# A hybrid attention layer in FP32 pieces on one core: channel-major x, and 1/rms multiplied in where projection groups leave PSUM

## The chip, the cores and the metric

One core of one Trainium2 chip runs the whole layer. The metric is the device time of one execution in microseconds, as the median of the runs. Lower is better.

## The reference

The layer takes 288 tokens (256 of a prompt and 32 of a later chunk with 256 cached positions) of 2,048 channels. What matters here:

```python
def rmsnorm(x, g):
    xf = x * lax.rsqrt(jnp.mean(x * x, axis=-1, keepdims=True) + EPS)
    return xf * g

xn = rmsnorm(h, norm_g)
aq, ak, av, agate, iq, ik, iw, cq, ckv, kr, bgate, mg = split_proj(xn @ w_in)
# sparse attention A: indexer (iq, ik, iw), top-k, then aq, ak, av; gated by silu(agate)
# latent attention B: cq and ckv normed and projected up, kr the shared rotary key; gated by silu(bgate)
g = sigmoid(mg)
m = g[..., :D] * y_a + g[..., D:] * y_b
y = rmsnorm(h + m @ w_out, final_g)
```

`xn @ w_in` is linear in x, and 1/rms is one number per token, so it can be applied to x or to each column of the projection.

## The kernel before

Everything is FP32. A product of two FP32 matrices is made of three products of pieces on TensorE (`three`): each operand is split into a high piece (ScalarE, a cast to the type that TensorE takes at full rate) and the rest (VectorE, a subtraction). Activations stand with channels on partitions and 288 tokens in the free dimension.

**Steps and groups.** Weights come in steps: 128 partitions x 2,048 numbers, loaded by SyncE into one of four `raw` buffers, split by ScalarE (`split_hi`, line 803) into one of two `w_hi` buffers and by VectorE (`split_lo`, line 1105, in the attentions line 1340) into one of two `w_lo` buffers. Two steps make a group of `w_in`: 256 output columns as two tiles of 128 x 288 in a pair of PSUM banks, 48 products of TensorE to a step. The order of the groups is fixed: the small one (`ik`, `iw`, `kr`; `G_SMALL`), four of the indexer's queries (`G_IQ`), `ak`, `av`, four of `cq` and `ckv` (`G_CQ`), four of `aq` (`G_AQ`), four merge gates that fill TensorE during attention A (`G_FILL_A`), the latent's own projections, four merge gates during attention B (`G_FILL_B`), eight more (`G_MG`), eight of the silu gates (`G_GATE`). Then the outputs `y`, `w_out` and the last norm.

Each engine has its own program in a fixed order, written out by hand; semaphores count what is done. `step_done` counts steps that TensorE finished, `lo_done` splits, `pair_read` groups that were read out of PSUM. TensorE waits for `lo_done` of a step and, before it writes a pair of banks again, for `pair_read`. A step's `w_hi` may be overwritten when the step two before it is done.

**The start.** SyncE loads x as it lies in memory, tokens on partitions (`x_tok`). ScalarE and VectorE square and add it up, and VectorE makes 1/rms by a reciprocal of ScalarE's root and one refining step (`refine`), and from it a diagonal matrix `diag` per token tile. TensorE turns each of the 16 channel tiles by a product with `diag` (line 499), which multiplies 1/rms in. ScalarE (line 824) and VectorE (line 1138) read the turned tile from PSUM, multiply by `norm_g` and split it into `x_hi` and `x_lo`. The small group's products follow the turning by four tiles (`LAG`).

**Reading groups out.** ScalarE copies each finished group to SBUF: `to_stage` (line 836) for those that are rotated, line 886 for `cq` and `ckv`. For the gates it reads PSUM with the tanh itself (`merge_tanh`, line 952; `gate_tanh`, line 1024), and VectorE's `gated` (line 1400) reads the gate group a second time. VectorE rotates staged groups (`rotate`).

**The attentions.** Per unit u of rows, TensorE makes `scores(u + 1)`, turns the probabilities of u (line 624, waits `pn_ready`), and multiplies the values of u - 1; between units it works on a part of a merge group (`fill`). VectorE takes the row maximum (line 1301 or 1308), ScalarE the exponential (line 931), VectorE normalises (line 1317), ScalarE copies the turned probabilities (line 942). Every 16 parts of `fill` a step is finished, and `after` splits a later step: VectorE in two halves with the next row maximum between them; every 32 parts `after` also reads a finished merge group.

## Time and profile before

| | |
|---|---|
| runs | 919.01, 918.8, 913.64 us; median 918.8 |
| the profiled execution's own time | span 914.2 us, from its first to its last instruction; the time around the span isn't recorded |
| TensorE busy | 883.3 us (97%) |
| VectorE busy | 494.1 us (54%) |
| ScalarE busy | 352.3 us (39%) |
| first product | 13.40 us |
| DMA | 135.08 MB, mean 148 GB/s |

The profile is one execution on the chip. Busy time of TensorE is modelled, since its products overlap; how closely they follow one another is read from their starts. The chain that ended last is followed back from the last instruction to what released each.

### The profile page before, as it was taken

To read this page: it belongs to the slowest core of one execution; us is meant where nothing else is said; L and a number is where in the kernel's file an instruction comes from. 1 tells how busy PE (TensorE), PEld (TensorE's weight loads), DVE (VectorE), ACT (ScalarE), POOL (GpSimd) and SP (SyncE) were. 2 spreads that over 40 slices of the span, in tenths; PEclk is the share of its full clock that TensorE was granted. 3 is DMA by queue.
4 is the path that set the end of the run, shared out by engine and by line. 5 is a ranking of instruction groups with operands and counts; after the bars stand their busy time and mean duration, and the time that the engine had idled before them with its cause. 6 is when DMAs were issued, how large, how long until landed. Compare 5 with 4: busy or idle time off the path is not lost.

```text
span 914.2 us, 15326 instructions
## 1 busy us (share of the span) xinstructions
PE 883.3 (97%) x6398; PEld 856.1 (94%) x6398; DVE 494.1 (54%) x728; ACT 352.3 (39%) x451; POOL 20.7 (2%) x40
## 2 busy tenths in 40 slices
PE   4999999999999999999999999999999999999993
PEld 3899988999999999879999999999999999999993
DVE  4365685667986644244554343345556566644453
ACT  4333443434354555123334333243433323333542
POOL 3010000200000000000000000000000000000000
PEclk9999999999999999999999999999999999999997
DMA  9455422544454244212335555454555545584502
GB/s 302 143 173 180 143 92 93 187 152 155 139 166 127 76 168 138 92 47 92 108 94 169 162 159 177 145 184 145 176 161 162 179 148 173 187 291 152 171 0 103
DMA packets 123646, 135.08 MB, mean 148 GB/s; under 512 B 2592, under 2 KB 119376, under 8 KB 122896
## 3 DMA queue, kind: packets, MB, share of 16 engines
q1 hardware_dynamic: 121712, 127.41, 44.4%
q0 software_dynamic: 1888, 7.01, 2.2%
q8 instruction: 34, 0.56, 0.3%
q14 instruction: 12, 0.10, 0.0%
HBM read 130.72 MB, written 3.69 MB: 147 GB/s over the span
## 4 chain that ended last, share of the span: by engine, by line
PE 94%; DVE 3%; ACT 1%; DMA 1%; issue 1%; SPq 0%; DVEq 0%; ACTq 0%; PEldq 0%
PE ps L439 27%; PE ps L441 27%; PE ps L440 26%; PE ps L499 2%; PE ps L550 2%; PE ps L645 2%; PE ps L720 1%; DVE w_lo L1340 1%; PE ps L722 1%; PE ps L721 1%; ACT w_hi L803 1%; DMA x_tok<-in_x_prompt 1%; PE ps L612 1%; PE ps L624 1%; PE ps L613 1%; PE ps L778 1%
## 5 line engine op out<-in xcount | busy, mean ns | idle before, releaser
L439 PE MATMUL ps<-x_hi,w_hi 128*128 128x288 f32 x1504 | 453.3, 301 | 0.5 <-DVE w_lo L1340 0.5
L440 PE MATMUL ps<-x_lo,w_hi 128*128 128x288 f32 x1504 | 445.5, 296 | 0.0
L441 PE MATMUL ps<-x_hi,w_lo 128*128 128x288 f32 x1504 | 444.3, 295 | 0.0
L1105 DVE TENSOR_TENSOR w_lo<-raw,w_hi 128x2048 fp32r<-128x2048 f32 (+1 forms) x102 | 232.8, 2282 | 264.5 <-ACT w_hi L803 263.5
L803 ACT CAST w_hi<-raw 128x2048 fp32r<-128x2048 f32 (+1 forms) x118 | 223.6, 1895 | 389.2 <-PE ps L441 358.3
L439 PEld LDWEIGHTS ps<-x_hi,w_hi 128*128 128x128 f32 x1504 | 283.9, 189 | 4.3 <-issue 3.0
L441 PEld LDWEIGHTS ps<-x_hi,w_lo 128*128 128x128 f32 x1504 | 284.9, 189 | 0.0
L440 PEld LDWEIGHTS ps<-x_lo,w_hi 128*128 128x128 f32 x1504 | 284.4, 189 | 0.1
L441 PE MATMUL ps<-og_hi,w_lo 128*128 128x288 f32 x256 | 75.9, 296 | 0.0
L439 PE MATMUL ps<-og_hi,w_hi 128*128 128x288 f32 x256 | 75.7, 296 | 0.0
L440 PE MATMUL ps<-og_lo,w_hi 128*128 128x288 f32 x256 | 74.6, 292 | 0.0
L440 PEld LDWEIGHTS ps<-og_lo,w_hi 128*128 128x128 f32 x256 | 48.8, 191 | 0.0
L1340 DVE TENSOR_TENSOR w_lo<-raw,w_hi 128x1024 fp32r<-128x1024 f32 x32 | 38.7, 1221 | 18.3 <-ACT w_hi L803 18.3
L439 PEld LDWEIGHTS ps<-og_hi,w_hi 128*128 128x128 f32 x256 | 48.1, 188 | 0.0
L441 PEld LDWEIGHTS ps<-og_hi,w_lo 128*128 128x128 f32 x256 | 48.0, 187 | 0.0
L499 PE MATMUL ps<-diag,x_tok 128*128 128x128 f32 (+1 forms) x96 | 22.8, 375 | 13.4 <-DVE diag L1133 13.4
L499 PEld LDWEIGHTS ps<-diag,x_tok 128*128 128x128 f32 (+1 forms) x96 | 18.4, 258 | 17.4 <-DVE diag L1133 13.4
L942 ACT COPY probs_tb<-ps 128x256 f32<-128x256 f32 (+1 forms) x18 | 5.9, 326 | 41.8 <-PE ps L624 41.8
L1211 DVE SCALAR_TENSOR_TENSOR score<-relu_ring,iw_tok,score 128x128 f32<-128x128 f32 (+2 forms) x45 | 20.1, 447 | 1.7 <-ACT relu_ring L877 0.2
L439 PE MATMUL ps<-ckv_hi,w_hi 128*128 128x272 f32 x64 | 18.7, 292 | 1.1 <-PE ps L441 0.6
L550 PE MATMUL ps<-ik_t,iq_t 128*128 128x128 f32 (+2 forms) x96 | 19.5, 354 | 0.0
L441 PE MATMUL ps<-ckv_hi,w_lo 128*128 128x272 f32 x64 | 18.4, 288 | 0.0
(215 smaller groups left out, 725.9 us busy)
## 6 DMA issues: line engine op xcount, KB each, us to landing
raw<-in_w_in SPq DMA_DIRECT2D x76, 1024.0 KB, 5.2
raw<-in_w_out SPq DMA_DIRECT2D x16, 1024.0 KB, 5.5
raw<-in_w_o_a SPq DMA_DIRECT2D x8, 1024.0 KB, 5.4
raw<-in_w_o_b SPq DMA_DIRECT2D x8, 1024.0 KB, 5.4
raw<-in_w_uq SPq DMA_DIRECT2D x4, 768.0 KB, 4.5
x_tok<-in_x_prompt SPq DMA_DIRECT2D x2, 1024.0 KB, 6.7
raw<-in_w_in SPq DMA_DIRECT2D x4, 512.0 KB, 10.3
raw<-in_w_uk SPq DMA_DIRECT2D x2, 1024.0 KB, 5.1
```

Source lines behind the costliest of these rows:

```text
L439: nc.tensor.matmul(out, hi, x_h, start=first, stop=False)
L440: nc.tensor.matmul(out, hi, x_l, start=False, stop=False)
L441: return nc.tensor.matmul(out, lo, x_h, start=False, stop=last)
L499: last = nc.tensor.matmul(ps[:, 2 + k % 6, t0:t0 + n], x_tok[0:n, tt, k * P:(k + 1) * P], diag[0:n, tt, 0:n], start=True, stop=True)
L550: last = nc.tensor.matmul(ps[0:n, 4 + u % 4, j * nk:(j + 1) * nk], iq_t[:, h // 2, t0:t0 + n], ik_t[:, h % 2, k0:k0 + nk], start=True, sto ...
L612: nc.tensor.matmul(out, qn_t[:, hh, t0:t0 + n], kb_t[:, hh, k0:k0 + nk], start=True, stop=False)
L613: last = nc.tensor.matmul(out, qr_t[:, hh // 2, t0:t0 + n], kr_t[:, hh % 2, k0:k0 + nk], start=False, stop=True)
L645: last = nc.tensor.matmul(ps[:, 7, width * i:width * (i + 1)], v, probs_t[0:nk, u % 2, j, width * i:width * (i + 1)], start=j == 0, stop=j ...
L803: nc.scalar.copy(w_hi[:, step % 2, 0:n], raw[:, step % RAW, 0:n]).then_inc(hi_done, 1)
L1105: nc.vector.tensor_tensor(w_lo[:, step % 2, 0:n], raw[:, step % RAW, 0:n], w_hi[:, step % 2, 0:n].bitcast(F32), ALU.subtract).then_inc(lo_ ...
L1211: ins = nc.vector.scalar_tensor_tensor(out=s, in0=r, scalar=w, in1=s, op0=ALU.mult, op1=ALU.add)
L1340: ins = nc.vector.tensor_tensor(w_lo[:, step % 2, cols], raw[:, step % RAW, cols], w_hi[:, step % 2, cols].bitcast(F32), ALU.subtract)
```

## The change

The arrays `x_t` and `w_small` are laid out on the host: x with channels on partitions, and the small group's columns of `w_in` side by side. SyncE loads both in quarters of four channel tiles, by turns. ScalarE and VectorE split each quarter of weights and of x (times `norm_g`) from SBUF, and TensorE's small group begins with the first tile. No tile is turned.

1/rms is made beside it: ScalarE squares `x_t`, VectorE adds over the 16 tiles, TensorE adds over partitions by a product with ones behind the first indexer group, and VectorE and ScalarE make `x_rstd`, which stands on all partitions. Every group is read out of PSUM by VectorE, which multiplies by `x_rstd` (`scaled`); ScalarE's `to_stage` and copies go, and its tanh works in SBUF on what VectorE has read. The small group has banks of its own (4 and 5), so TensorE first waits for `pair_read` two groups on.

```diff
+        small = ps[:, 4:6, 0:NTOK]
         @block.sync
-            for tt, (t0, n) in enumerate(TOK):
-                src = d["x_sample"] if tt == 0 else d["x_prompt"][t0 - DEC:t0 - DEC + n, :]
-                sp.dma_start(x_tok[0:n, tt, :], src).then_inc(x_landed[tt], 16)
+            for q in range(4):
+                ks = slice(QUARTER * q, QUARTER * q + QUARTER)
+                dst = raw[:, q // 2, 1024 * (q % 2):1024 * (q % 2) + 1024].rearrange("p (k n) -> p k n", k=QUARTER)
+                sp.dma_start(dst, d["w_small"][:, ks, :]).then_inc(small_landed[q], 16)
+                sp.dma_start(x_t[:, ks, :], d["x_t"][:, ks, :]).then_inc(x_landed[q], 16)
...
         @block.gpsimd
-            pool.dma_start(ident[:], d["ident"]).then_inc(consts_landed, 16)
             pool.dma_start(norm_g[:], d["norm_g"]).then_inc(consts_landed, 16)
-            pool.wait_ge(x_landed[2], 16)
+            pool.wait_ge(x_landed[3], 16)
...
         @block.tensor
-                if group >= 2:
+                if group >= 3:
                     pe.wait_ge(pair_read, group - 1 + 2 * it)
...
-                        last = nc.tensor.matmul(ps[:, 2 + k % 6, t0:t0 + n], x_tok[0:n, tt, k * P:(k + 1) * P],
-                                                diag[0:n, tt, 0:n], start=True, stop=True)
...
+            for k in range(KD):
+                half, row_tile = k // KH, k % KH
+                if k % QUARTER == 0:
+                    pe.wait_ge(lo_piece, k // QUARTER + 1)
+                pe.wait_ge(xlo_done, k + 1)
...
+            w_in_group(G_IQ)
+            pe.wait_ge(ones_set, 1)
+            pe.wait_ge(xss_done, 1)
+            nc.tensor.matmul(ps[:, 6, 0:NTOK], ones[:], x_ss[:], start=True, stop=True).then_inc(xsum_ready, 1)
+            for g in range(G_IQ + 1, G_AK):
+                w_in_group(g)
...
         @block.scalar
+            act.wait_ge(consts_landed, 16)
+            for q in range(4):
+                cols = slice(1024 * (q % 2), 1024 * (q % 2) + 1024)
+                act.wait_ge(small_landed[q], 16)
+                nc.scalar.copy(w_hi[:, q // 2, cols], raw[:, q // 2, cols]).then_inc(hi_piece, 1)
+                act.wait_ge(x_landed[q], 16)
+                for k in range(QUARTER * q, QUARTER * q + QUARTER):
+                    nc.scalar.activation(x_hi[:, k, :], x_t[:, k, :], ACT.Copy,
+                                         scale=norm_g[:, k:k + 1]).then_inc(xhi_done, 1)
...
+            for half in range(2):
+                split_hi(2 + half)
+                ks = slice(KH * half, KH * half + KH)
+                nc.scalar.activation(x_sq[:, ks, :], x_t[:, ks, :], ACT.Square).then_inc(xsq_done, 1)
+            act.wait_ge(xvar_done, 1)
+            nc.scalar.activation(x_root[:], x_var[:], ACT.Sqrt).then_inc(xroot_done, 1)
+            act.wait_ge(pair_read, 1)
...
             def merge_tanh(group, it=0):
-                group_ready(group, it)
-                nc.scalar.activation(merge_g[:, bass.ds(it * 4 + merge_tile(group), 2), :], pair(group), ACT.Tanh,
-                                     scale=0.5).then_inc(pair_read, 1)
+                act.wait_ge(pair_read, group + 1 + 2 * it)
+                tiles = merge_g[:, bass.ds(it * 4 + merge_tile(group), 2), :]
+                nc.scalar.activation(tiles, tiles, ACT.Tanh, scale=0.5).then_inc(merge_done, 1)
...
         @block.vector
+            split_lo(2)
+            split_lo(3)
+            dve.wait_ge(xsq_done, 2)
+            nc.vector.tensor_reduce(x_ss[:], x_sq[:].rearrange("p k t -> p t k"), AX_X, ALU.add).then_inc(xss_done, 1)
+            dve.wait_ge(xsum_ready, 1)
+            nc.vector.tensor_scalar(x_var[:], ps[:, 6, 0:NTOK], 1.0 / D_MODEL, EPS, ALU.mult, ALU.add)\
+                .then_inc(xvar_done, 1)
+            dve.wait_ge(xroot_done, 1)
+            settled(nc.vector.reciprocal(x_rstd[:, 0, :], x_root[:]))
+            refine(x_rstd[:, 0, :], x_var[:], x_root[:])
...
+            def scaled(dst, src, group, it=0):
+                dve.wait_ge(step_done, steps_of(group) + 2 + RAW * it)
+                nc.vector.tensor_tensor(dst, src, x_rstd[:].broadcast_to([P, 2, NTOK]), ALU.mult).then_inc(pair_read, 1)
+
+            def merge_scaled(group, it=0):
+                scaled(merge_g[:, bass.ds(it * 4 + merge_tile(group), 2), :], pair(group), group, it)
...
             for g in range(G_IQ, G_AK):
                 for half in range(2):
                     split_lo(2 * g + 2 + half)
+                scaled(z_stage[:, g % 2, :, :], pair(g), g)
                 rotate(g, iq_t[:, 2 * (g - G_IQ):2 * (g - G_IQ) + 2, :], 1, SWAP_8)
...
+                if half == 1:
+                    dst = lat_tiles[:, 2 * (g - G_CQ):2 * (g - G_CQ) + 2, :] if g < G_AQ else z_stage[:, g % 2, :, :]
+                    scaled(dst, pair(g), g)
...
+                    if last and i % (4 * HALF_TILE) == 4 * HALF_TILE - 1:
+                        if group == G_FILL_A:
+                            dve.wait_ge(lat_lo, 2)
+                        merge_scaled(group + i // (4 * HALF_TILE))
...
+            def gate_scaled(group, it=0):
+                scaled(gate_x[:, group % 2, :, :], pair(group), group, it)
```

**VectorE around the first indexer group.** The rows of before begin with the split of step 3; the narrow rows after it are the small group's rotations, and the last row is the splits of steps 4 and 5.

```order
L1105 TENSOR_TENSOR w_lo<-raw,w_hi 128x2048
L1166 STREAM_SHUFFLE z_shuf<-z_stage 64x288
L1167 COPY ik_z<-z_stage 64x288
L1168 TENSOR_TENSOR z_cos<-z_stage,rope_sb 64x288
L1169 TENSOR_TENSOR z_shuf<-z_shuf,rope_sb 64x288
L1170 TENSOR_TENSOR ik_z<-z_cos,z_shuf 64x288
L1172 COPY ik_t<-ik_z 64x288 x2
L1173 TENSOR_TENSOR z_cos<-z_stage,rope_sb 64x288
L1175 TENSOR_TENSOR z_shuf<-kr_swap,rope_sb 64x288
L1179 TENSOR_TENSOR kr_t<-z_cos,z_shuf 64x288 x2
L1105 TENSOR_TENSOR w_lo<-raw,w_hi 128x2048 x2
```

In the changed kernel the splits of steps 2 and 3 stand first here (the rotations of the small group and the splits of steps 4 and 5 follow behind the last row shown):

```order
L1074 TENSOR_TENSOR w_lo<-raw,w_hi 128x2048 x2
L1101 TENSOR_REDUCE x_ss<-x_sq 128x288
L1103 TENSOR_SCALAR x_var<-ps 128x288
L1106 RECIPROCAL x_rstd<-x_root 128x288
L1079 TENSOR_TENSOR x_root<-x_rstd 128x288
L1080 TENSOR_TENSOR x_root<-x_root,x_var 128x288
L1081 TENSOR_SCALAR x_root<-x_root 128x288
L1082 TENSOR_TENSOR x_rstd<-x_rstd,x_root 128x288
L1117 TENSOR_TENSOR z_stage<-ps,x_rstd 128x576
```

The sum over tiles, the variance from TensorE's product, the reciprocal, `refine` and the reading of the small group now stand ahead of the rotations, and so ahead of the split of step 4.

**VectorE at a merge group in attention A.** First before: half a split, a row maximum, the other half, then the values of a unit and its normalising.

```order
L1340 TENSOR_TENSOR w_lo<-raw,w_hi 128x1024
L1301 ISA masked,mx<-ps,work 128x256
L1301 ISA mx 128x1
L1309 TENSOR_SCALAR neg_mx<-mx 128x1
L1340 TENSOR_TENSOR w_lo<-raw,w_hi 128x1024
L1329 COPY o_t<-ps 128x128
L1316 RECIPROCAL inv_p<-sum_p 128x1
L1317 TENSOR_SCALAR probs_a<-probs_a,inv_p 128x256
```

And in the changed kernel:

```order
L1320 TENSOR_TENSOR w_lo<-raw,w_hi 128x1024
L1281 ISA masked,small_t<-ps,work 128x256
L1281 ISA small_t 128x1
L1289 TENSOR_SCALAR small_t<-small_t 128x1
L1320 TENSOR_TENSOR w_lo<-raw,w_hi 128x1024
L1117 TENSOR_TENSOR merge_g<-ps,x_rstd 128x576
L1309 COPY o_t<-ps 128x128
L1296 RECIPROCAL small_t<-small_t 128x1
L1297 TENSOR_SCALAR probs_a<-probs_a,small_t 128x256
```

The reading of the merge group stands between the second half of the split and the normalising.

**ScalarE at the same place**, with the semaphores that each row waits for (`L942` and `L913` are the copies of turned probabilities, `L931` and `L902` the exponentials). Before:

```order
L931 ACTIVATE probs_a,sum_p<-masked,neg_mx 128x128 [waits pt_ready,neg_ready]
L803 CAST w_hi<-raw 128x2048 [waits step_done,raw_landed1]
L952 ACTIVATE merge_g<-ps 128x576 [waits step_done,lat_lo]
L942 COPY probs_ta<-ps 128x128 [waits o_ready,pt_ready]
L931 ACTIVATE probs_a,sum_p<-masked,neg_mx 128x256 [waits pt_ready,neg_ready]
```

And in the changed kernel:

```order
L902 ACTIVATE probs_a,small_t<-masked,small_t 128x128 [waits pt_ready,neg_ready]
L800 CAST w_hi<-raw 128x2048 [waits step_done,raw_landed1]
L924 ACTIVATE merge_g<-merge_g 128x576 [waits pair_read]
L913 COPY probs_ta<-ps 128x128 [waits o_ready,pt_ready]
L902 ACTIVATE probs_a,small_t<-masked,small_t 128x256 [waits pt_ready,neg_ready]
```

The tanh waits for VectorE's `pair_read` in place of TensorE's `step_done`; the copy and the exponential stay behind it.

## Rows read from the trace of the kernel before

**Rows 1.** The page's first part: busy us, share of the span, instructions
```profile
PE 883.3 (97%) x6398; PEld 856.1 (94%) x6398; DVE 494.1 (54%) x728; ACT 352.3 (39%) x451; POOL 20.7 (2%) x40
```

**Rows 2.** The chain that ended last, in order of time: start us, us, what
```profile
13.40 8.64 PE ps L499 x30
...
25.91 0.24 PE ps L439
...
34.40 0.13 PE ps L439
...
188.40 1.94 PE ps L570 x8
```

**Rows 3.** The timeline, ScalarE and VectorE: start us, us, instruction, [idle before]
```profile
63.66 1.91 ACT L803 CAST w_hi<-raw 128x2048 fp32r<-128x2048 f32 x1 [4.48 <-PE ps L441]
...
55.10 0.47 DVE L1166 STREAM_SHUFFLE z_shuf<-z_stage 64x288 f32<-64x288 f32 x1
...
55.94 0.45 DVE L1168 TENSOR_TENSOR z_cos<-z_stage,rope_sb 64x288 f32<-64x288 f32 x1
...
60.23 2.29 DVE L1105 TENSOR_TENSOR w_lo<-raw,w_hi 128x2048 fp32r<-128x2048 f32 x1
```

**Rows 4.** A DMA issue (KB, us to landing); windows of the first stretch
```profile
norm_g_sb<-in_norm_g POOLq DMA_DIRECT2D x1, 8.0 KB, 5.7
...
4.00:8.00 4.00, 0.00 (x0) 0.00 (x0) 2.29 (x2) 1.00 (x1) 0.00 (x0) 1.00 1.01 406
...
9.00:13.00 4.00, 0.00 (x0) 0.00 (x0) 2.94 (x11) 1.36 (x4) 3.31 (x5) 1.00 1.19 294
```

**Rows 5.** Windows: length, busy us of each engine, granted clock, DMA share, GB/s
```profile
416.30:419.70 3.40, 3.40 (x16) 3.40 (x15) 0.01 (x1) 0.00 (x0) 0.00 (x0) 0.50 0.00 0
...
904.50:914.00 9.50, 0.00 (x0) 0.00 (x0) 2.97 (x6) 2.19 (x2) 0.00 (x0) 0.50 0.68 248
```

**Rows 6.** The timeline: operations of the kind that the change adds
```profile
178.17 1.17 ACT L902 ACTIVATE sq_z<-lora_z 128x1152 f32<-128x1152 f32 x1
...
231.30 3.75 DVE L1268 RECIPROCAL lat_r<-lat_r 128x576 f32<-128x576 f32 x1
...
405.09 0.46 DVE L1308 TENSOR_REDUCE mx<-ps 128x1 f32<-128x288 f32 x1 [0.88 <-PE ps L613]
```

**Rows 7.** The timeline, VectorE: a split, and a reading of PSUM
```profile
500.98 2.29 DVE L1105 TENSOR_TENSOR w_lo<-raw,w_hi 128x2048 fp32r<-128x2048 f32 x1 [4.11 <-ACT w_hi L803]
...
631.14 0.75 DVE L1400 SCALAR_TENSOR_TENSOR gate_t<-gate_t,ps 128x576 f32<-128x576 f32 x1
```

**Rows 8.** The stretch of the aq groups: its window, and rows at its beginning
```profile
231.30:265.00 33.70, 33.69 (x257) 32.80 (x256) 32.89 (x43) 14.83 (x13) 1.61 (x3) 1.00 0.55 175
...
229.09 2.29 DVE L1105 TENSOR_TENSOR w_lo<-raw,w_hi 128x2048 fp32r<-128x2048 f32 x1 [4.06 <-ACT w_hi L803]
...
231.61 1.91 ACT L803 CAST w_hi<-raw 128x2048 fp32r<-128x2048 f32 x1 [2.55 <-PE ps L441]
```

**Rows 9.** First attention, 277 to 282: ScalarE's timeline, then the chain that ended last
```profile
277.38 0.64 ACT L952 ACTIVATE merge_g<-ps 128x576 f32<-128x576 f32 x1
...
279.30 0.51 ACT L931 ACTIVATE probs_a<-masked,neg_mx 128x256 f32<-128x256 f32 x1 [1.00 <-DVE neg_mx L1309]
...
279.27 1.13 DVE w_lo L1340
...
280.71 0.36 DVE probs_a L1317
...
281.12 0.44 PE ps L624 x2
```

**Rows 10.** End of attention A, a unit of B: timeline, then chain
```profile
329.35 2.36 DVE L1340 TENSOR_TENSOR w_lo<-raw,w_hi 128x1024 fp32r<-128x1024 f32 x2 [0.83 <-ACT w_hi L803]
...
434.44 0.35 DVE L1317 TENSOR_SCALAR probs_b<-probs_b,inv_p 128x256 f32<-128x256 f32 x1
...
435.85 0.22 PE ps L624 x2
```

More of the change, by code:

```diff
@@ L211, in row @@
             return (*made, start)
-        (x_hi, x_lo, raw, w_hi, w_lo, ident, ones, rope_tab, norm_g, lora_g, ss, var, root, rstd,
-         mx, neg_mx, sum_p, inv_p, o_base) = row(
+        (x_hi, x_lo, raw, w_hi, w_lo, ident, ones, rope_tab, norm_g, lora_g, small_t, x_rstd, o_base) = row(
             -(-nc.sbuf_base // 64) * 64,
@@ L217, in hybrid_layer @@
             ("w_hi", [P, 2, 2048], F32R), ("w_lo", [P, 2, 2048], F32R), ("ident_sb", [P, P]), ("ones", [P, P]),
-            ("rope_sb", [P, 6, NTOK]), ("norm_g_sb", [P, KD]), ("lora_g", [P, 2, KL]), ("ss", [P, 4]), ("var", [P, 4]), ("root", [P, 4]), ("rstd", [P, 4]), ("mx", [P, 2]),
-            ("neg_mx", [P, 2]), ("sum_p", [P, 2]), ("inv_p", [P, 2]))
+            ("rope_sb", [P, 6, NTOK]), ("norm_g_sb", [P, KD]), ("lora_g", [P, 2, KL]), ("small_t", [P, 24]),
+            ("x_rstd", [P, 1, NTOK]))
+        ss, var, root, rstd = (small_t[:, 4 * i:4 * i + 4] for i in range(4))
+        mx, neg_mx, sum_p, inv_p = (small_t[:, 16 + 2 * i:18 + 2 * i] for i in range(4))
         o_t, arena = at("o_t", [P, 16, NTOK], o_base)
@@ L1125, in _ @@
-            dve.wait_ge(ss_done, 1)
-            settled(nc.vector.tensor_tensor(ss[:, 2:3], ss[:, 2:3], ss[:, 3:4], ALU.add))
-            nc.vector.tensor_scalar(var[:, 0:3], ss[:, 0:3], 1.0 / D_MODEL, EPS, ALU.mult, ALU.add).then_inc(var_done, 1)
-            dve.wait_ge(root_done, 1)
-            settled(nc.vector.reciprocal(rstd[:, 0:3], root[:, 0:3]))
-            refine(rstd[:, 0:3], var[:, 0:3], root[:, 0:3])
-            dve.wait_ge(consts_landed, 32)
-            for tt in range(3):
-                last = nc.vector.tensor_scalar(diag[:, tt, :], ident[:], rstd[:, tt:tt + 1], None, ALU.mult)
@@ L1134, in _ @@
-            last.then_inc(diag_done, 1)
-            split_lo(0)
-            for k in range(KD):
-                dve.wait_ge(xhi_done, k + 1)
-                nc.vector.scalar_tensor_tensor(out=x_lo[:, k, :], in0=ps[:, 2 + k % 6, 0:NTOK], scalar=norm_g[:, k:k + 1],
-                                               in1=x_hi[:, k, :].bitcast(F32), op0=ALU.mult,
-                                               op1=ALU.subtract).then_inc(xlo_done, 1)
-                if k in SPLIT_AT:
-                    split_lo(SPLIT_AT[k])
+            dve.wait_ge(consts_landed, 16)
@@ new lines, in _ @@
+            for q in range(4):
+                cols = slice(1024 * (q % 2), 1024 * (q % 2) + 1024)
+                dve.wait_ge(hi_piece, q + 1)
+                nc.vector.tensor_tensor(w_lo[:, q // 2, cols], raw[:, q // 2, cols], w_hi[:, q // 2, cols].bitcast(F32),
+                                        ALU.subtract).then_inc(lo_piece, 1)
+                for k in range(QUARTER * q, QUARTER * q + QUARTER):
+                    dve.wait_ge(xhi_done, k + 1)
+                    nc.vector.scalar_tensor_tensor(out=x_lo[:, k, :], in0=x_t[:, k, :], scalar=norm_g[:, k:k + 1],
+                                                   in1=x_hi[:, k, :].bitcast(F32), op0=ALU.mult,
+                                                   op1=ALU.subtract).then_inc(xlo_done, 1)
@@ L1159, in rotate @@
                 dve.wait_ge(roped, roped_by(group))
-            split_lo(3)
+            scaled(z_stage[:, 0, :, :], small, G_SMALL)
             dve.wait_ge(halves_cleared, 4)
@@ L1387, in _ @@
                 split_lo(STEP_MG + 2 + half)
+            merge_scaled(G_MG)
             with dve.Fori(0, 3) as it:
-                for j in range(4):
-                    split_lo(STEP_MG + 4 + j, it)
+                for j in range(2, 4):
+                    for half in range(2):
+                        split_lo(STEP_MG + 2 * j + half, it)
+                    merge_scaled(G_MG + j - 1, it)
             for half in range(2):
                 split_lo(STEP_GATE + half)
+            merge_scaled(G_GATE - 1)
+            def gate_scaled(group, it=0):
+                scaled(gate_x[:, group % 2, :, :], pair(group), group, it)
             def gated(group, it=0):
@@ L1410, in gated_lo @@
                                         ALU.subtract).then_inc(gated_lo_done, 1)
-            for half in range(2):
-                split_lo(STEP_GATE + 2 + half)
+            split_lo(STEP_GATE + 2)
+            gate_scaled(G_GATE)
+            split_lo(STEP_GATE + 3)
             gated(G_GATE)
@@ L1422, in _ @@
             gated_lo(G_END - 2)
+            gate_scaled(G_END - 1)
             gated(G_END - 1)
```

143 lines of the change are left out of this document (46 added, 97 removed).

## Prediction

> **What bounds the kernel now.** I read the page first. TensorE is busy for 97% of the span [rows 1], so a change is worth what it adds to or takes from TensorE's idle time and products. The chain in order of time then shows the start: 30 products with the diagonal open TensorE's work at 13.40 and take 8.64 us, and a projection product goes out every 0.24 us; from 34.4 on every 0.13 us [rows 2]. That is 288 columns at 1.2 GHz, and then the upper level: TensorE works 21 us at half pace. ScalarE's rows date the first point after it: the cast that waits for the end of the first indexer group starts at 63.66 [rows 3]; there TensorE begins the second one, its step 4. Lastly the timeline of the attentions shows where VectorE and ScalarE already end the wait.
>
> **What the change removes.** 96 products with the diagonal, at both levels of the clock, the squares, the root and the diagonal ahead of them. The first projection product no longer waits for 1/rms.
>
> **The new start, step by step (estimates, us from the span's start).** The gain `norm_g` took 5.7 from issue to landing [rows 4]; issued first, at 1.3, it lands at 7.0. DMA moved 406 GB/s in rows of 8 KB, 294 in rows of 512 B [rows 4]; the new descriptors are 4 KB and 4.6 KB, so I take 400: the four pairs, 4.46 MB, are in by 14.6, the first by 6.4. By 294 the last lands near 18, and nothing below moves, since each quarter is in when VectorE comes to it. VectorE spends per quarter one `w_lo` of 1,024 (half of 2.29) and four `x_lo` (0.45, as the other 288-wide operation [rows 3]): 2.95. It starts at 8.0 behind ScalarE's first cast, so TensorE starts at 9.7 and the last `x_lo` is there at 19.9.
> TensorE has 96 products: 1.44 per k at 0.24, 0.80 at 0.133. How long it stays at the low level isn't shown for dense products from a cold start. Bounds: 3.4, the low stretch at 416.3, which dense products ended [rows 5]; 20.6, as now among products with the diagonal. I take 5.1, near the first, since only dense products run: 3.5 k by 14.8, 12.5 more by 24.8. Every microsecond longer costs 0.44 here. Bounds of the end: 24.0 and 31.7.
>
> **The wait it adds.** Behind the small projection TensorE has one indexer group: two halves of 6.4, to 37.6. In it ScalarE splits step 3 and squares (26.7 to 28.8; 1,152 columns took 1.17 [rows 6]), and VectorE reduces 4,608 elements, at 1.1 ns (2.29 for 2,048 [rows 3]) to 1.6 ns (0.46 for 288 [rows 6]): 5.1 to 7.4 us, ended between 34 and 36.5. The group hides it; strided at twice the lower price it would cost 1.6. Then the product with ones, 0.49 (a quarter of 1.94 [rows 2]). What follows is a chain with nothing else for TensorE, because `split_lo(4)`, which its next step waits for, stands behind all of it on VectorE: var 0.45, root on ScalarE 0.45, reciprocal 1.9 (half of 3.75 [rows 6]), four refining operations 1.8, `scaled` 0.75 (the 576-wide reading of PSUM on VectorE [rows 7]), the small projection's rotations 5.1 (55.10 to 60.23 [rows 3]) and `w_lo` 2.3. From 38.1, with 0.5 of handing over: 51.3. TensorE stands still for 13.2 us.
> Before, that step began at 63.6; gain 12.3. But after an idle stretch the clock is low: in the tail, with no product for 9.5 us, it was granted 0.50, as in the 3.4 us at 416.3 [rows 5]. At half pace 3.4 us lose 1.7; with 5.1 us, as above, 2.5 (bounds 1.7 and 10.3). The Trainium skill says the same ("TensorE: Matmul & The Clock Gate", section "Why this matters for your kernels": idle gaps between bursts of matmuls drop the clock back), and speaks against this change; without the drop the sum would be 2.5 lower, 918.4. The rows agree, so 2.5 stays. **Start: -9.8** (bounds: -11.4 with both low stretches short, +4.9 with both long).
>
> **What moves from ScalarE to VectorE.** 39 groups are now read from PSUM by VectorE, 0.75 each [rows 7], and ScalarE no longer reads the groups from PSUM (0.64, as its tanh from there [rows 9]). In the indexer, merge and gate loops VectorE idles between steps, 4.11 us ahead of the row of that kind [rows 7], so it costs nothing there; without that cover it would be 0.75 a group. Two places have no cover.
> *The four groups of aq.* VectorE is busy for 32.89 of 33.7 us [rows 8]. Its `w_lo` at 229.09 ends at 231.4 and TensorE's step begins with it: ScalarE's next cast waits for the step before until 231.61. Four `scaled` (order rows of the change) lie in the chain from there to the first row maximum. TensorE's own slack in it, read step by step, is 0.1, 0.8, 1.1, 0.7, 1.3, so 3.0 added on VectorE becomes **+2.4** (bounds 0.6 and 3.0).
> *The tanh in the attentions.* It was ScalarE's alone: split at 275.6, tanh 277.38, copy, exponential 279.30 [rows 9]. Now it waits for `merge_scaled`, which stands behind VectorE's row maximum and second half of `w_lo`, and the copy and the next exponential are queued behind it on ScalarE. In the trace that half ends at 280.40; add 0.75, tanh 0.64, copy 0.27, exponential with its read-out 0.7, normalise 0.5 and hand-overs: 283.2, where TensorE's transposes started at 281.12 right behind the normalised row [rows 9]. That is 2.1. The pattern comes three times in the first attention (slack 0, 0.2, 0): 6.2. At its end the q projection's third tile waits for the group that is read behind `w_lo` (329.35 + 2.36 [rows 10]) and 0.75, 1.2 later than it began. In the second attention one of three is like it, but the row was normalised at 434.8 and TensorE came at 435.85 [rows 10]: 1.1; one has 2 us of room, one loses 0.9. **+9.5** (bounds 3.5: only VectorE's 0.75 five times; 13: no slack anywhere).
> At the gates the reading comes ahead of the `w_lo` it used to follow: 0.
>
> **Sum.** -9.8 + 2.4 + 9.5 = +2.1. It is made on an execution with a span of 914.2; the runs took 913.6 to 919.0, median 918.8, and I carry the difference to the median: **921**. That is 0.2%; about 1% (9.2 us) is what a measurement of this kernel can tell from no change.
>
> **Rivals.**
> *The waits in the attentions are covered.* For it: TensorE had almost no stall there. Against it: the chain runs from VectorE to the transposes without a gap [rows 9]. Time: 918.8 - 9.8 + 2.4 = 911.4, and 909.0 if aq is covered too. 0.15.
> *The clock stays low as long as at the start now (slower).* 20.6 in place of 5.1 costs 6.9 at the first products and 7.8 behind the idle stretch: 935.6. It decides from 15.5 us more at the low level, both places together. For it: the 20.6 now; against it: rows 5 and the dense products. 0.12.
> *The stalls in the attentions drop the clock.* Five stalls of 1 to 2 us lie beside short products like those ahead of 416.3; a low stretch of 3.4 behind each costs 1.7: up to 8.5, 929.4; behind half of them 925. 0.20.
> *The start isn't shortened, since DMA sets it.* That would need the last quarter 4 us later than I have it, at 18.6; 294 GB/s gives 18. Under 0.03, in the forecast's range.
>
> **How the numbers follow.** The forecast keeps 0.53; its own range, from the bounds nearest the chosen values, is 916 to 925. 910 to 929 leaves out the second rival and the ends of the other two. Faster by over 1% needs the first rival in full and a little more: 0.10. Slower by over 1%: the second, and a third of the third, and some unknown: 0.20.
>
> **What would show it.** First product near 9.7; the distance 0.13 from about 15; small projection done near 25; one idle stretch of TensorE of about 13 us from 38, ended by `w_lo`, with low-level products behind it; second indexer group from 51. In the aq groups TensorE waits 2 to 3 us for `w_lo`. In the attentions waits of about 2 us for the normalised row, with ScalarE's tanh waiting for VectorE. Wrong if the idle stretch is under 8 us or the tanh's waits don't reach TensorE (then 911), or if low-level products last over 10 us (then over 928).

## The result, and the profile after

The changed kernel took 925.1 us (924.8 to 925.8), the kernel before beside it 916.2 (913.6 to 919.0): 1.0112 times as long, 95% interval 1.0082 to 1.0141. On a second chip it was 924.6 against 913.7, 1.0108 (1.0069 to 1.0148; beside the filled waits, below). So it is slower by 1.1%. The two profiled executions differ by 9.1 us (spans 923.3 and 914.2). Three single runs far off the others (4,367 us with the merge group read ahead, 4,868 with the filled waits, 1,449 of the kernel before) are left out of every comparison.

The page's first part (busy us, share, instructions) and its row of TensorE's clock in 40 slices:

```profile
PE 872.9 (95%) x6304; PEld 846.6 (92%) x6304; DVE 527.9 (57%) x761; ACT 345.4 (37%) x436; POOL 20.7 (2%) x40
...
PEclk9979999999999999999999999999999999999997
```

TensorE is busy for 10 us less than before [rows 1], in a span that is 9 us longer: 95% in place of 97%. Where it waits is told by its timeline. These are all its rows of the changed kernel with an idle time of over 0.6 us ahead of them, up to the outputs; columns as in [rows 3]:

```profile
9.30 0.58 PE L443 MATMUL ps<-x_hi,w_hi 128*128 128x288 f32 x1 [9.30 <-DVE x_lo L1093]
...
51.76 0.61 PE L443 MATMUL ps<-x_hi,w_hi 128*128 128x288 f32 x1 [13.19 <-DVE w_lo L1074]
...
223.06 0.38 PE L443 MATMUL ps<-x_hi,w_hi 128*128 128x288 f32 x1 [0.81 <-DVE w_lo L1074]
...
260.85 0.55 PE L621 MATMUL ps<-ident_sb,probs_a 128*128 128x128 f32 x3 [0.88 <-DVE probs_a L1297]
...
276.45 0.44 PE L621 MATMUL ps<-ident_sb,probs_a 128*128 128x128 f32 x2 [2.02 <-DVE probs_a L1297]
...
300.54 0.33 PE L621 MATMUL ps<-ident_sb,probs_a 128*128 128x128 f32 x1 [1.96 <-DVE probs_a L1297]
...
320.95 0.44 PE L621 MATMUL ps<-ident_sb,probs_a 128*128 128x128 f32 x2 [2.02 <-DVE probs_a L1297]
...
336.46 0.40 PE L443 MATMUL ps<-cq_hi,w_hi 128*128 128x288 f32 x1 [1.07 <-DVE merge_g L1117]
...
442.36 0.44 PE L621 MATMUL ps<-ident_sb,probs_b 128*128 128x128 f32 x2 [0.91 <-DVE probs_b L1297]
...
487.95 0.33 PE L621 MATMUL ps<-ident_sb,probs_b 128*128 128x128 f32 x1 [0.61 <-DVE probs_b L1297]
```

Before, such a list has one row, the 13.4 us ahead of the first product [rows 2]. The second row here is the idle stretch at the start, the third and fourth are the aq groups' cost, the next three the waits for a normalised row in the first attention, 336.46 the one at its end, the last two lie in the second attention.

Behind the first products, five stretches at half pace are new against the kernel before. The windows' columns are those of [rows 5], the granted clock is the third number from the end:

```profile
51.76:56.00 4.24, 4.24 (x17) 4.24 (x18) 4.16 (x5) 0.00 (x0) 0.00 (x0) 0.50 0.74 232
...
277.90:281.30 3.40, 3.40 (x14) 3.13 (x14) 0.29 (x1) 0.00 (x0) 0.00 (x0) 0.50 0.17 56
...
301.80:305.10 3.30, 3.30 (x14) 3.30 (x15) 1.91 (x4) 1.65 (x1) 0.00 (x0) 0.50 0.02 9
...
322.30:325.60 3.30, 3.30 (x15) 3.21 (x15) 0.37 (x2) 0.00 (x0) 0.00 (x0) 0.50 0.03 9
...
462.30:465.60 3.30, 3.30 (x14) 3.24 (x15) 0.77 (x3) 0.77 (x4) 0.00 (x0) 0.50 0.98 306
```

Each of the first four begins behind a wait of that list: 51.76 behind 13.19 us, and 277.9, 301.8 and 322.3 lie 1.3 to 1.5 us behind the ends of the three waits of 2 us. The last one has no wait close ahead of it (the nearest ended at 442.36), but 24 products with 32 columns, like the one of before at 416.3 [rows 5], which the changed kernel has as well (from 421.2). So this fifth one can't be put down to a wait.

The start of the same work in both traces, read from TensorE's rows (the ends of steps from the casts that wait for them), tells what each place costs (us; the difference is after minus before, and its steps are the costs):

| place | before | after | difference |
|---|---|---|---|
| end of step 9, the last of the indexer's queries | 102.07 | 92.39 | -9.7 |
| end of step 21, ahead of the aq groups | 204.08 | 194.81 | -9.3 |
| first unit of attention A turned | 267.53 | 260.85 | -6.7 |
| unit 4, and unit 5 | 281.12, 284.44 | 276.45, 281.32 | -4.7, -3.1 |
| unit 10, and unit 11 | 301.57, 305.38 | 300.54, 305.91 | -1.0, +0.5 |
| unit 15, and unit 16 | 318.48, 321.80 | 320.95, 325.81 | +2.5, +4.0 |
| first unit of attention B turned | 407.88 | 413.50 | +5.6 |
| its seventh unit | 435.69 | 442.36 | +6.7 |
| its 13th unit | 462.83 | 471.05 | +8.2 |
| its last unit | 482.31 | 491.37 | +9.1 |

From there to the end nothing changes. In sum: start -9.7, indexer +0.4, aq +2.6, the three waits in attention A +6.0 and the low stretches behind them +4.7, its end +1.6 (1.07 of it in one wait), two waits in attention B +1.9, a low stretch there +1.5: +9.0, and 9.1 by the table's last row.

How the wait at unit 4 comes about, on VectorE:

```profile
272.56 1.22 DVE L1320 TENSOR_TENSOR w_lo<-raw,w_hi 128x1024 fp32r<-128x1024 f32 x1
...
273.69 0.75 DVE L1117 TENSOR_TENSOR merge_g<-ps,x_rstd 128x576 f32<-128x576 f32 x1
...
276.04 0.35 DVE L1297 TENSOR_SCALAR probs_a<-probs_a,small_t 128x256 f32<-128x256 f32 x1
```

and on ScalarE:

```profile
274.47 0.68 ACT L924 ACTIVATE merge_g<-merge_g 128x576 f32<-128x576 f32 x1 [3.62 <-DVE merge_g L1117]
...
275.06 0.25 ACT L913 COPY probs_ta<-ps 128x128 f32<-128x128 f32 x1
...
275.21 0.51 ACT L902 ACTIVATE probs_a<-masked,small_t 128x256 f32<-128x256 f32 x1
```

The second half of the split ends at 273.78 and the reading of the merge group follows; the tanh has waited 3.62 us for it; the copy and the exponential start behind the tanh, and the row is normalised at 276.04. This is the chain that the prediction worked out, with its 2.1 us measured as 2.02.

At the start, VectorE:

```profile
29.11 8.59 DVE L1101 TENSOR_REDUCE x_ss<-x_sq 128x288 f32<-128x4608 f32 x1
...
39.58 1.95 DVE L1106 RECIPROCAL x_rstd<-x_root 128x288 f32<-128x288 f32 x1 [0.51 <-ACT x_root L820]
...
43.38 0.76 DVE L1117 TENSOR_TENSOR z_stage<-ps,x_rstd 128x576 f32<-128x576 f32 x1
...
48.22 1.05 DVE L1151 TENSOR_TENSOR kr_t<-z_cos,z_shuf 64x288 f32<-64x288 f32 x2
...
49.42 4.49 DVE L1074 TENSOR_TENSOR w_lo<-raw,w_hi 128x2048 fp32r<-128x2048 f32 x2
```

The sum over tiles ends at 37.70, as TensorE ends the first indexer group; the splits of steps 4 and 5 (the last row, two of them) come 12 us later, behind the whole chain, the reading of the small group and its rotations. TensorE begins in the middle of that row, at 51.76. In the aq groups VectorE is full, as before [rows 8]:

```profile
222.34:255.50 33.16, 32.38 (x242) 31.92 (x243) 32.41 (x42) 13.11 (x10) 1.59 (x3) 1.00 0.52 161
```

### The profile page after: what moved, and what is told of

Its sections match the earlier page's. It is cut to its first block, busy times and chain, and to the rows that moved or that the text cites. A ratio compares the mean times of both kernels' runs of the same rounds, so it can differ in the third digit from the quotient of the medians.

```text
span 923.3 us, 15145 instructions
## 1 busy us (share of the span) xinstructions
PE 872.9 (95%) x6304; PEld 846.6 (92%) x6304; DVE 527.9 (57%) x761; ACT 345.4 (37%) x436; POOL 20.7 (2%) x40
## 4 chain that ended last, share of the span: by engine, by line
PE 81%; DVE 12%; ACT 4%; issue 1%; DMA 1%; DVEq 0%; ACTq 0%; POOL 0%; PEldq 0%; POOLq 0%
PE ps L443 24%; PE ps L444 24%; PE ps L445 24%; DVE w_lo L1074 2%; ACT w_hi L800 2%; PE ps L548 2%; DVE w_lo L1320 2%; PE ps L642 2%; PE ps L717 1%; PE ps L719 1%; PE ps L718 1%; DVE x_ss L1101 1%; PE ps L621 1%; PE ps L775 1%; PE ps L609 1%
## 5 line engine op out<-in xcount | busy, mean ns | idle before, releaser
L1074 DVE TENSOR_TENSOR w_lo<-raw,w_hi 128x2048 fp32r<-128x2048 f32 (+1 forms) x100 | 228.1, 2282 | 233.6 <-ACT w_hi L800 232.5
L800 ACT CAST w_hi<-raw 128x2048 fp32r<-128x2048 f32 (+1 forms) x116 | 219.5, 1893 | 356.7 <-PE ps L445 328.1
L445 PEld LDWEIGHTS ps<-x_hi,w_lo 128*128 128x128 f32 x1504 | 288.2, 192 | 0.0
L444 PEld LDWEIGHTS ps<-x_lo,w_hi 128*128 128x128 f32 x1504 | 287.4, 191 | 0.1
L924 ACT ACTIVATE merge_g<-merge_g 128x576 f32<-128x576 f32 (+1 forms) x16 | 11.0, 686 | 53.4 <-DVE merge_g L1117 53.4
L913 ACT COPY probs_tb<-ps 128x256 f32<-128x256 f32 (+1 forms) x18 | 5.8, 322 | 36.4 <-PE ps L621 36.4
L444 PE MATMUL ps<-ckv_lo,w_hi 128*128 128x272 f32 x64 | 18.4, 288 | 0.0
```

The lines of the kernel that those rows point to most:

```text
L444: nc.tensor.matmul(out, hi, x_l, start=False, stop=False)
L445: return nc.tensor.matmul(out, lo, x_h, start=False, stop=last)
L800: nc.scalar.copy(w_hi[:, step % 2, 0:n], raw[:, step % RAW, 0:n]).then_inc(hi_done, 1)
L924: nc.scalar.activation(tiles, tiles, ACT.Tanh, scale=0.5).then_inc(merge_done, 1)
L1074: nc.vector.tensor_tensor(w_lo[:, step % 2, 0:n], raw[:, step % RAW, 0:n], w_hi[:, step % 2, 0:n].bitcast(F32), ALU.subtract).then_inc(lo_ ...
```

## Experiments

Two theories stood against each other. One: the attentions lose by a queue (tanh behind VectorE's reading, exponential behind the tanh), and each wait of 2 us lets the clock fall, which costs some 1.5 more each time. The other: VectorE's 0.75 us are too much wherever they stand, and the low stretches belong to the short products there, waits or not. All times below stand beside runs of the kernel before on the same chip, 913.6 to 915.9 (medians).

**The tanh behind the exponential.** The edit, on ScalarE in the attentions alone:

```diff
                     copy_turned(u)
                     if u + 1 < end:
                         exponentials(u + 1)
+                    tanh_of(group, filling(u - first - 1, end - first, filled))
```

(`tanh_of` is the tanh taken out of `after`, which no longer calls it; the last two turns call it behind `after`.)

> The changed kernel with one thing moved: in the attentions ScalarE's tanh over a merge group stands behind the copy of the turned probabilities and the exponential, not ahead of them. VectorE's order stays. Theory (the queue behind the tanh makes the waits, and a wait of 2 us is followed by a low stretch of the clock): TensorE's three waits of 2.0 us for the normalised row shrink to 0.9, since normalising then follows VectorE's reading and its copy directly; without the low stretches 925.1 - 3 x 1.1 - 3 x 1.5 = 917.3; if waits of 0.9 drop the clock as well, 921.8. Rival (VectorE's reading of 0.75 us alone makes the waits): the waits stay at 2.0, 925.

912.3 us, 0.9986 (0.9971 to 1.0001) of the kernel before. TensorE's waits (what waits for whom: us in total, times, longest):

```profile
PE ps L621 <- DVE probs_a L1302: 2.8, 4, 0.9
```

One of the four is the 0.87 of the aq groups, the other three are 0.5 to 0.7: what is left of 2 us when only the place in ScalarE's queue is changed. No stretch of attention A is at half pace, so these waits don't drop the clock here. The expectation of 917.3 was 5 us too high: it left out that the second attention's two waits go too (1.9), and a low stretch there (1.5), the waits in the first shrank further than to 0.9 (0.7 together), and the two low stretches at the start (first products, and behind the idle time) were together 0.8 us cheaper in this execution. The rival (VectorE's 0.75 alone) is out.

**The merge group read ahead of the split.** On VectorE in the attentions alone:

```diff
                 for i in part:
+                    if first and i % (4 * HALF_TILE) == 4 * HALF_TILE - 1:
+                        if group == G_FILL_A:
+                            dve.wait_ge(lat_lo, 2)
+                        merge_scaled(group + i // (4 * HALF_TILE))
                     if i % (2 * HALF_TILE) == 2 * HALF_TILE - 1:
                         step = steps_of(group) + i // (2 * HALF_TILE) + 2
                         dve.wait_ge(hi_done, step + 1)
...
-                    if last and i % (4 * HALF_TILE) == 4 * HALF_TILE - 1:
-                        if group == G_FILL_A:
-                            dve.wait_ge(lat_lo, 2)
-                        merge_scaled(group + i // (4 * HALF_TILE))
```

> The changed kernel with one thing moved: in the attentions VectorE reads a finished merge group ahead of the first half of the split, where it waits for ScalarE's cast anyway, not behind the second half. ScalarE's order stays. Theory: the three waits of 2.0 us and the 1.1 us at the end of the first attention fall to 0.3 or less, the 0.9 us in the second attention too, and the three low stretches of the clock (1.5 us each) go with them: 925.1 - 5.9 - 1.1 - 0.9 - 4.5 = 912.7. Rival (the low stretches come from the short products there, whatever the waits are): they stay, 917.2. Rival (VectorE's time is short wherever the reading stands): 920 or more.

908.6 us, 0.9946 (0.9928 to 0.9964).

```profile
PE ps L621 <- DVE probs_a L1297: 0.9, 1, 0.9
```

That one wait is the aq groups'. Every wait of over 0.6 us in the attentions is gone, the one at the end of attention A too, and no low stretch lies in attention A; one lies in attention B. VectorE's timeline shows why it costs nothing, with ScalarE's cast in the first row:

```profile
268.10 1.90 ACT L800 CAST w_hi<-raw 128x2048 fp32r<-128x2048 f32 x1
...
269.44 0.75 DVE L1117 TENSOR_TENSOR merge_g<-ps,x_rstd 128x576 f32<-128x576 f32 x1
...
270.11 1.22 DVE L1324 TENSOR_TENSOR w_lo<-raw,w_hi 128x1024 fp32r<-128x1024 f32 x1
...
271.77 1.22 DVE L1324 TENSOR_TENSOR w_lo<-raw,w_hi 128x1024 fp32r<-128x1024 f32 x1
```

VectorE reads the group while ScalarE casts for the split. The 0.75 us were never too much; their place was. It is 16 us less than the changed kernel, 4 more than expected: again the second attention, where this expectation counted one wait and no low stretch, and 0.9 at the start, together some 3 of the 4. Of the 16 us, 1.5 come from one low stretch less in attention B; these stretches have no wait close ahead of them there, so that part may be chance.

**The splits first at the start.**

```diff
+            split_lo(4)
             dve.wait_ge(xsum_ready, 1)
             nc.vector.tensor_scalar(x_var[:], ps[:, 6, 0:NTOK], ...)
+            split_lo(5)
             dve.wait_ge(xroot_done, 1)
...
             scaled(z_stage[:, 0, :, :], small, G_SMALL)
+            scaled(z_stage[:, 1, :, :], pair(G_IQ), G_IQ)
+            split_lo(6)
```

(ScalarE casts for steps 4 and 5 ahead of the root, for step 6 ahead of the small group's copies; on both engines the loops behind go on from step 7.)

> The changed kernel with the start reordered: the splits of steps 4, 5 and 6 stand between the operations that make 1/rms on VectorE and ScalarE, not behind them and the rotations of the small group, and VectorE reads the first indexer group early. Theory: TensorE's idle 13.2 us from 38.6 fall to about 2 (the split of step 4 follows the sum over tiles, 37.7 + 2.3), and the low stretch behind them, which cost 2.5, goes: 925.1 - 11.2 - 2.5 = 911.4; 913.9 if 2 us of idle time still drop the clock. Rival (VectorE's whole chain is what is too long, so that the idle time returns ahead of steps 6 to 8): 5 to 8 us come back, 917 to 920.

911.4 us, 0.9964 (0.9943 to 0.9984).

```profile
PE ps L621 <- DVE probs_a L1304: 6.9, 4, 2.0
...
PE ps L443 <- DVE w_lo L1076: 2.2, 2, 1.4
```

The second row holds the 0.8 of the aq groups and 1.4 us ahead of step 4, which were 13.2. Nothing comes back later: the first unit of attention A is turned at 246.04, 14.8 us earlier than in the changed kernel. The attentions still have their three waits of 2 us, and low stretches behind two of them, one twice as long as the others:

```profile
262.00:265.30 3.30, 3.30 (x16) 3.30 (x16) 0.74 (x3) 0.76 (x3) 0.00 (x0) 0.50 0.54 188
...
285.90:292.60 6.70, 6.70 (x28) 6.25 (x28) 2.20 (x7) 2.55 (x4) 0.00 (x0) 0.50 0.18 69
```

The third wait had none in this execution. So the clock does not fall behind each wait of 2 us.

**The kernel before with VectorE reading the merge groups.** One part of the change alone, in both attentions:

```diff
+            def merge_read(group):
+                dve.wait_ge(step_done, steps_of(group) + 2)
+                nc.vector.tensor_scalar(merge_g[:, merge_tile(group):merge_tile(group) + 2, :], pair(group), 1.0, None,
+                                        ALU.mult).then_inc(pair_read, 1)
```

(called behind the second half of the split; ScalarE's tanh waits for `pair_read` and works in `merge_g`)

> The kernel before with one part of the change alone: in both attentions VectorE reads the merge groups from PSUM (by a product with 1.0), and ScalarE's tanh works in SBUF behind that. Start and all else as before. Theory: three waits of 2 us with a low stretch each (3.5 together), 1.1 to 1.6 at the end of the first attention and 1 to 2 in the second: 12 to 14 us slower than before. Rival (the loss in the attentions needs the new start or the busier VectorE of the aq groups): under 5 us slower. Rival (waits without the clock): 8 us slower.

927.4 us, 1.0160 (1.0124 to 1.0197): 13.8 us slower than the 913.6 beside it.

```profile
PE ps L624 <- DVE probs_a L1320: 6.0, 3, 2.0
...
PE ps L624 <- DVE probs_b L1320: 1.5, 2, 0.9
...
PE ps L439 <- DVE merge_g L1354: 1.1, 1, 1.1
```

The same waits, to a tenth of a microsecond, without the new start and without the fuller aq groups. Of the three waits of 2 us one has a low stretch behind it in the profiled execution:

```profile
324.60:327.90 3.30, 3.30 (x15) 3.21 (x15) 0.39 (x2) 0.00 (x0) 0.00 (x0) 0.50 0.02 5
```

So the loss in the attentions is this one part's. From the first unit of attention A to the last of attention B this version loses 12.4 us against the kernel before, the changed kernel 15.7; the changed kernel has two low stretches more there.

**The waits filled.** The changed kernel, with products that nobody uses where TensorE would stand still:

```diff
+                    if u in (4, 10, 15):
+                        n = group + filling(u - first, end - first, filled)[-1] // (4 * HALF_TILE)
+                        for k in range(18):
+                            nc.tensor.matmul(ps[:, 2 * (n % 2), NTOK:512], x_hi[:, k % KD, 0:P],
+                                             x_hi[:, k % KD, 0:512 - NTOK], start=False, stop=False)
                     turn_probs(u)
```

> The changed kernel with 18 products of 224 columns (0.104 us each, 1.87 together, into free columns of the bank pair that is being filled) put ahead of the turning of the probabilities at the three places where TensorE waits 2.0 us. Their results go nowhere. Nothing comes earlier by it: the normalised row sets the time as before. Theory (the idle 2 us let the clock fall): no low stretch behind these three places, 925.1 - 4.5 = 920.6. Rival (the clock falls by the short products there, idle or not): the low stretches stay, 925 or somewhat more.

Beside it the changed kernel again:

> The changed kernel as it is, beside the others of this job, so that its time and the kernel before are read on one chip: 925, and 9 to 12 us above the kernel before.

Its three waits are 2.02, 1.96 and 2.02 us again. Two of them are followed by a low stretch in this execution, the second by one of twice the length:

```profile
275.30:278.60 3.30, 3.30 (x16) 3.30 (x16) 0.74 (x3) 0.56 (x3) 0.00 (x0) 0.50 0.44 152
299.20:305.90 6.70, 6.70 (x29) 6.25 (x28) 2.35 (x8) 2.43 (x5) 0.00 (x0) 0.50 0.11 43
```

The filled waits took 919.3 us, the changed kernel 924.6. TensorE's rows of the three fillings, and the window over attention A:

```profile
273.01 2.25 PE L657 MATMUL ps<-x_hi 128*128 128x224 f32 x18
...
295.50 2.35 PE L657 MATMUL ps<-x_hi 128*128 128x224 f32 x18
...
314.42 2.25 PE L657 MATMUL ps<-x_hi 128*128 128x224 f32 x18
```

```profile
262.00:350.00 88.00, 85.73 (x645) 81.97 (x644) 47.81 (x122) 43.62 (x89) 0.00 (x0) 1.00 0.36 112
```

The turned rows come as late as in the changed kernel: against the kernel before, unit 3 is turned 7.8 us earlier, unit 6 5.9, unit 12 3.7, unit 15 1.8, so 6.0 are lost at the three places as there. But the granted clock is 1.00 over the whole stretch, and the runs lie at 916.9 to 920.8, all below the lowest of the changed kernel (924.2). So the 4.7 us behind the waits are the clock's, and it falls there because TensorE stands still: with the same delay, and products in it, it stays up. From the first unit of attention A to the last of B this version loses 11.1 us against the kernel before, the changed kernel 15.7.

**Both reorderings, and the rotation tables.** First the reading ahead of the split and the splits first, together:

> The two reorderings together: the merge groups read ahead of the split (908.6 alone), and the splits of steps 4 to 6 ahead of the end of the rms chain. If the start's gain and the attentions' are independent, as the theory has it, the start takes another 14 off: 894.6, and 18 to 19 us below the kernel before. Rival (the start's gain is eaten by what follows, as a busier VectorE or a low clock): 900 or more.

895.95 us, 0.9795 (0.9757 to 0.9833): the two gains add up to the expected 894.6, less 1.4. In the profiled execution a low stretch stands behind the 1.4 us that are left of the idle time at the start:

```profile
PE ps L443 <- DVE w_lo L1076: 2.2, 2, 1.4
```

```profile
39.60:42.80 3.20, 3.20 (x15) 3.20 (x15) 3.20 (x2) 0.00 (x0) 0.57 (x1) 0.50 0.97 300
```

The other three runs took the same time with a higher mean granted clock (0.993 against 0.990), so that this stretch costs the 1.4 us is a reading of the profiled execution alone and isn't shown for the others.

Then the aq groups relieved of 1/rms:

```diff
+                if i == 3:
+                    settled(nc.vector.tensor_tensor(rope_tab[:, 0:2, :], rope_tab[:, 0:2, :],
+                                                    x_rstd[:].broadcast_to([P, 2, NTOK]), ALU.mult))
...
-                    dst = lat_tiles[...] if g < G_AQ else z_stage[:, g % 2, :, :]
-                    scaled(dst, pair(g), g)
+                if half == 1 and g < G_AQ:
+                    scaled(lat_tiles[...], pair(g), g)
```

> As the two reorderings together, with one thing more: in the aq groups VectorE doesn't multiply by 1/rms. It multiplies the two rotation tables by it once, in the cq groups, and ScalarE copies the aq groups out of PSUM as in the kernel before. Theory (VectorE is full in the aq stretch and its four readings cost TensorE 2.4): the wait of 0.8 for the split and of 0.9 for the first normalised row go, 2.0 to 2.6 us less than the two reorderings alone: 892.3. Rival (the stretch loses its time elsewhere, as to ScalarE's cast): within 0.5 of the two reorderings.

893.9 us, 0.9774 (0.9736 to 0.9813): 2.0 less, where 2.0 to 2.6 were expected; in the traces the first unit of attention A is turned 2.65 us earlier.

```profile
PE ps L443 <- DVE w_lo L1084: 1.4, 1, 1.4
```

The wait of 0.8 and that of 0.9 are gone, only the start's 1.4 is left.

**The sum in halves, and a warm start.** The sum over 16 tiles in two pieces, so that the split of step 4 is ready in time:

```diff
+            for half in range(2):
+                split_lo(2 + half)
+                dve.wait_ge(xsq_done, half + 1)
+                nc.vector.tensor_reduce(x_ss[:, half, :], x_sq[:, KH * half:KH * half + KH, :].rearrange("p k t -> p t k"),
+                                        AX_X, ALU.add).then_inc(xss_done, 1)
```

> As the version with the tables, with VectorE's sum over the 16 tiles (8.6 us in one piece) made in two halves, the first while it would wait for step 3, and TensorE adding both by two products with ones. So the split of step 4 comes before TensorE asks for it. Theory: the remaining wait of 1.4 us ahead of step 4 goes, and the low stretch behind it (3.4 us, 1.7 lost) too; a second product costs 0.5: 893.9 - 1.4 - 1.7 + 0.5 = 891.3. Rival (the short products with ones let the clock fall, wait or not): 893.

891.9 us, 0.9738 (0.9685 to 0.9792), 2.0 less, but on another chip (the kernel before took 915.9 on it, 913.7 beside the tables). In the profiled execution no wait and no low stretch is left at the start behind the first products.

```profile
22.46 4.44 DVE L1112 TENSOR_REDUCE x_ss<-x_sq 128x288 f32<-128x2304 f32 x1
...
29.02 4.43 DVE L1112 TENSOR_REDUCE x_ss<-x_sq 128x288 f32<-128x2304 f32 x1
```

And 18 products of ones with ones ahead of the first one:

```diff
+            pe.wait_ge(ones_set, 1)
+            for _ in range(18):
+                nc.tensor.matmul(ps[:, 7, 0:P], ones[:], ones[:], start=True, stop=True)
```

> As the version with half sums, with 18 products of 128 columns (ones with ones, result unused) at TensorE's beginning, where it waits 9.2 us for the first split. Theory (the first products go out at half pace, 9.2 to 13 or 15, because TensorE stood still before): all 96 products of the small group at 0.133 to 0.16 us, its end 1.9 to 2.8 us earlier, 888.5 to 889.4. Rival (VectorE's splits of x pace the small group): the end 1 us earlier at most, 890.3.

890.5 us, 0.9729 (0.9677 to 0.9780).

```profile
1.02 5.88 PE L498 MATMUL ps<-ones 128*128 128x128 f32 x36 [1.02 <-POOL ones L396]
...
9.04 0.37 PE L443 MATMUL ps<-x_hi,w_hi 128*128 128x288 f32 x1 [2.15 <-DVE x_lo L1107]
...
9.38 0.29 PE L445 MATMUL ps<-x_hi,w_lo 128*128 128x288 f32 x1
```

(Each product of ones is recorded as two.) The first useful product starts at 9.04, the second at 9.25, and the next ones follow every 0.133 us from there, not from 15 on. Attention A begins 2.4 us earlier than with half sums; the medians of four runs differ by 1.4, and their ranges overlap (888.9 to 890.8, and 890.5 to 893.2). The median lies nearer to the rival's 890.3 than to the theory's 888.5 to 889.4, but the rows rule out that VectorE's splits pace the small group. The half pace at the start is not equally long in each execution: 5.9 us in the trace with half sums, 2.8 in the one with the tables. At 0.44 us a microsecond, as in the forecast, full pace from the first is worth 1.2 to 2.6 us (an estimate). This version has the lowest median: 34 us below the changed kernel, 25 below the kernel before on its chip.

## Why the prediction was right, and where it failed

The range (910 to 929) held the time. The forecast of 921 was 4 us low, and its verdict was wrong at the bound it set itself: within 1% had 0.70, slower by over 1% had 0.20. The 1.1% lies just beyond that bound, with an interval of 0.8 to 1.4. Step by step:

- **The new start: right.** First product 9.30 (forecast 9.7); low level for 5.6 us (5.1); small projection done at 24.96 (24.8); idle stretch 13.19 us (13.2), from 38.57 to 51.76 (38.1 to 51.3); the low stretch behind it 4.24 us, a loss of 2.1 (2.5). Sum -9.7 (-9.8). The experiment with the splits first shows the cause named, VectorE's order. That the 5.1 and the 2.5 fit is in part luck: the forecast chose 5.1 between its bounds, and in the other traces without products ahead of them the first ones went at half pace for 2.8 to 5.9 us, those behind the idle stretch for 2.8 to 3.8. One term was mis-sized: the sum over tiles took 8.59 us, outside the bounds of 5.1 to 7.4. The indexer group hid it, as the prediction said of its cover, all but 0.2.
- **The aq groups: right in size.** +2.6 (2.4). It came as 0.81 at one split, 0.88 at the first normalised row and the rest in gaps of under 0.4 us that were not traced one by one; the version with tables shows that VectorE's four readings are the cause.
- **The waits in the attentions: right.** 2.02, 1.96 and 2.02 (three of 2.1), 1.07 at the end of attention A (1.2), 0.91 and 0.61 in B (1.1 and 0.9). The rival "covered" is out; it could have been had, though, by the order alone.
- **The clock in the attentions: the step that failed.** The sum carried nothing for it, and the rival "the stalls in the attentions drop the clock" had 0.20. It held for the three waits of 2 us: a low stretch behind each, 1.5 to 1.6 us (the rival had 1.7), 4.7 together. The other two of the rival's five stalls, 1.07 and 0.91 us, had none behind them. A fourth low stretch, in attention B (1.5), follows narrow products and no wait, so it is neither the rival's nor in the forecast's sum. Without all four the traces differ by 2.9, where the forecast's sum was 2.1. The filled waits show that the idle time drops the clock; the other experiments show how often. In the profiled executions with waits of 2 us and nothing in them, 8 of 12 were followed by a low stretch (the changed kernel three of three and two of three, splits first two of three, the part alone one of three), none of the three shorter ones of the tanh behind the exponential. The row to have weighed was [rows 5]: TensorE did not stand still ahead of 416.3 (no idle time of 0.4 us or more in attention B up to there), and yet the clock fell. With a wait of 2 us on top, 0.20 was too low a chance. The Trainium skill says that idle gaps between bursts of products drop the clock ("TensorE: Matmul & The Clock Gate", section "Why this matters for your kernels"). The traces agree in the direction, but that section speaks of longer gaps than these, and the measured 2 us decide. I drew on that page at the start, for 13 us, and not here.
- **The clock at both starts: out as a rival.** 5.6 and 4.2 us at the low level, not 20.6, and at most 5.9 in any trace with this start.
- **The base.** I carried the sum to the median of three runs, 918.8. On other chips the kernel before has medians of 913.6 (25 runs), 913.7 (13) and 915.9 (7), and single runs from 911.0 to 919.1. The forecast's difference of +2.1 answers to a measured one of 9 to 11; the high base hid a part of that miss. On a base of 913.7 the same sum gives 915.8, and the same range would end at 923.9, below the 924.6 measured beside it: that the range held is in part luck.

What stays open: the indexer's 0.4 (one wait of 0.18 for rotated queries is all that the trace shows), what decides whether a low stretch follows a given wait, and how long the first products stay at half pace. Why runs of the kernel before lie at about 911, 913.5, 916 and 919 was not traced.

## What to carry to other kernels

When work moves to another engine, look for the moment at which that engine waits anyway and put it there: the same 0.75 us, at each of a few merge groups, cost 14 to 16 us of the kernel's time behind a split, and nothing ahead of it. Price a stall of TensorE as the wait and the low stretch that may follow it; two reorderings of waits were worth 28.6 us here, the start without the turning products 9.7. And an idle stretch that is worked out ahead from another engine's order (13.2 us, measured 13.19) is a reason to change that order before the kernel is run.

## What the hardware showed beyond that

- Low stretches last 3.3 to 3.4 us or twice that (6.7 us at 285.9 with the splits first), and begin 0.2 to 1.5 us behind the end of the wait.
- The wait of 1.4 us at the start was followed by one in two of three versions, waits of 2 us in 8 of 12 cases; waits of 0.5 to 0.9 in attention A never were.
- Two units of attention B each make 24 products of 32 columns in a row. In the twelve traces 17 of these 24 places were followed by a low stretch, with no wait of over 0.6 us close ahead; every trace has one or two, not always behind the same unit.
- VectorE's sum over 16 tiles with a stride of 288 between the elements took 1.86 ns an element (8.59 us for 4,608), and 1.93 in halves (4.44 for 2,304), where a maximum over 288 neighbours in PSUM took 1.6 [rows 6] and an operation with two inputs 1.1 [rows 3].
- Behind 9 us without products TensorE takes its first ones at half pace even if they are dense: for 5.6 us in the changed kernel, 2.8 to 5.9 in the others. This is read from the distances of their starts (0.24 us against 0.133), since the granted clock of that window reads 1.00:

```profile
9.30:14.90 5.60, 5.60 (x23) 5.60 (x24) 5.60 (x11) 5.60 (x11) 0.00 (x0) 1.00 1.02 402
```

- Unused products ahead of them (5.9 us of them, ended 2.15 us earlier) were enough in the profiled execution to have full pace from the second product on, in spite of the 2.15 us without products between.
